# A step of a sparse-attention and MoE trunk: the sampled sequences' attention rebuilt on split products, and the first projections with 512-column matmuls

**Profile.** How to read it: one execution, slowest core, us unless ns; L and a number is a source line. 1 busy time by engine, 2 the same in 40 slices (tenths; PEclk the granted TensorE clock), 3 DMA queues, 4 the chain that set the end, 5 groups by cost and what they waited for, 6 DMA issues and landing times.

```text
span 2666.8 us, 33499 instructions
## 1 busy us (share of the span) xinstructions
PE 2221.2 (83%) x12663; PEld 1651.2 (62%) x12663; DVE 1275.7 (48%) x2026; ACT 987.2 (37%) x1276; POOL 217.3 (8%) x191
## 2 busy tenths in 40 slices
PE   7999999977999958888887067989907999999980
PEld 7999999974444335455554055645506888888870
DVE  4210323205666403232223682423327999999965
ACT  3111111102232313333332632113406877787752
POOL 0000000001222110000000001000021111111102
PEclk9999999978999979999998587989958999999995
DMA  4232433423000072333330316232209999999957
GB/s 159 96 126 61 148 108 126 155 74 133 12 5 9 4 300 109 161 135 135 135 135 9 131 37 197 85 136 102 96 25 401 414 416 413 415 410 412 416 197 299
DMA packets 108757, 462.52 MB, mean 173 GB/s; under 512 B 20784, under 2 KB 53472, under 8 KB 90776
## 3 DMA queue, kind: packets, MB, share of 16 engines
q1 hardware_dynamic: 73112, 321.68, 31.6%
q0 software_dynamic: 12448, 93.35, 8.5%
q10 hardware_dynamic: 23104, 46.20, 4.7%
HBM read 389.03 MB, written 79.05 MB: 176 GB/s over the span
## 4 chain that ended last, share of the span: by engine, by line
PE 73%; DVE 10%; DMA 6%; ACT 5%; issue 3%; POOL 1%; SPq 1%; ACTq 1%; DVEq 0%; POOLq 0%; PEldq 0%
PE ps L244 12%; PE ps L246 12%; PE ps L245 12%; PE ps L1436 9%; PE ps L2369 5%; PE ps L2294 4%; PE ps L1098 3%; PE ps L1080 2%; ACT arena L1578 2%; DMA arena<-in_rope 1%; PE ps L2788 1%; PE ps L1563 1%; DMA arena<-scratch_zT 1%; ACT arena L1596 1%; PE ps L1423 1%
## 5 line engine op out<-in xcount | busy, mean ns | idle before, releaser
L2920 DVE TENSOR_TENSOR e_low<-e_raw,e_high 128x2048 fp32r<-128x2048 f32 x192 | 430.8, 2287 | 55.6 <-ACT e_high L2858 55.6
L2858 ACT ACTIVATE e_high<-e_raw 128x2048 fp32r<-128x2048 f32 x192 | 356.7, 1911 | 18.9 <-ACT arena L2877 18.9
L1436 PE MATMUL ps<-arena 128*128 128x510 f32 (+1 forms) x512 | 230.8, 602 | 8.7 <-ACT arena L1578 8.7
L244 PE MATMUL ps<-e_high,e_x_high 128*128 128x512 f32 x512 | 203.3, 397 | 10.1 <-DVE e_low L2920 7.5
L246 PE MATMUL ps<-e_high,e_x_low 128*128 128x512 f32 x512 | 200.9, 392 | 0.0
L245 PE MATMUL ps<-e_low,e_x_high 128*128 128x512 f32 x512 | 200.6, 392 | 0.0
L244 PE MATMUL ps<-h_high,wc_high 128*128 128x352 f32 x576 | 187.1, 325 | 1.3 <-ACTq L602 1.3
L245 PE MATMUL ps<-h_low,wc_high 128*128 128x352 f32 x576 | 185.5, 322 | 0.0
L246 PE MATMUL ps<-h_high,wc_low 128*128 128x352 f32 x576 | 185.5, 322 | 0.0
L244 PE MATMUL ps<-w_high,h_high 128*128 128x256 f32 (+1 forms) x576 | 174.3, 303 | 7.8 <-DVE w_low L428 4.9
L245 PE MATMUL ps<-w_low,h_high 128*128 128x256 f32 (+1 forms) x576 | 173.1, 301 | 0.0
(11 more groups left out here) (526 smaller groups left out, 4054.5 us busy)
## 6 DMA issues: line engine op xcount, KB each, us to landing
e_raw<-in_w_gate SPq DMA_DIRECT2D x32, 2048.0 KB, 10.0
e_raw<-in_w_up SPq DMA_DIRECT2D x32, 2048.0 KB, 9.5
e_raw<-in_w_down SPq DMA_DIRECT2D x32, 2048.0 KB, 10.4
scratch_yb<-arena ACTq DMA_DIRECT2D x32, 512.0 KB, 10.7
scratch_zT<-arena ACTq DMA_DIRECT2D x24, 528.0 KB, 2.7
wc_raw<-in_w_cols SPq DMA_DIRECT2D x24, 512.0 KB, 5.6
arena<-in_x_all SPq DMA_DIRECT2D x18, 512.0 KB, 3.6
scratch_yb<-arena SPq DMA_DIRECT2D x16, 512.0 KB, 5.5
```

The lines of the kernel that those rows point to most:

```text
L244: nc.tensor.matmul(out, ah, bh, start=start, stop=False)
L1436: ins = nc.tensor.matmul(ps[:, 4 + c, 0:n], w1[:, c, m], turned_x[:, c, s2, KVH * part:KVH * part + n], start=(m == 0), stop=(m == 15))
L2858: nc.scalar.activation(high[m][:, c], raw[m][u][:, c], ACT.Copy).then_inc(high_ready[m], 1)
L2920: nc.vector.tensor_tensor(low[m][u][:, c], raw[m][u][:, c], high[m][:, c].bitcast(F32), ALU.subtract).then_inc(split_ready[m], 1)
```

**Starting point.**

| what | value |
|---|---|
| median of 3 runs | 2669.96 us (2669.7 to 2676.75) |
| the profiled execution's own time | 2668.67 us |
| its span | 2666.8 us |
| mean granted TensorE clock | 0.915 |
| PE busy | 2221.2 us, 83% |
| DVE busy | 1275.7 us, 48% |
| ACT busy | 987.2 us, 37% |
| stretch of `norm_rows` with matmuls, about | 19 to 267 us |
| stretch of `sample_stage`, about | 960 to 1472 us |

**Computes.**

```python
h = rmsnorm(x); z = h @ w_in                 # one combined projection
# sampled group, for each of the 8 sequences:
def compress_kv(kv, pe, w1, b1, w2, b2):     # rows of the paged cache, 16 rows to a chunk
    h_a = einsum('...nsckd,csdh->...nckh', ch, w1r[:, 0])      # first layer, both halves of the block
    h_b = einsum('...nsckd,csdh->...nckh', ch, w1r[:, 1])
    hid = gelu(h_a[..., :-1, :, :, :] + h_b[..., 1:, :, :, :] + c0)
    return einsum('...nckh,chd->...nckd', hid, w2) + b2        # 255 compressed keys and values
o_cmp, p_cmp = cmp_branch(...)               # attention over the compressed rows
idx, ok = select_blocks(p_cmp, ...)          # top 16 of 65 blocks by importance
o_s = sel_attend(...)                        # attention over the chosen blocks of 64 keys
o_w = shared_attend(...)                     # attention over the last 512 keys
# then HGRN2, merge, and a mixture of 32 experts with top-2 routing
```

**Change tried.**

1. `norm_rows`: matmuls of 512 columns (two groups of 256 side by side) in place of 256, with two pairs of PSUM banks in turn.
2. `columns_rotary`: the transposes of a token tile's queries and keys move to other places between the chunks.
3. `sample_stage`: compression's first layer becomes three fp32r products (weights rounded once, turned rows rounded per piece by ACT, the rest by DVE); two sequences are interleaved in a fixed schedule of 16 slots, where slot n of sequence b also holds a small step of sequence b or b - 1; the gather of compression rows is split in keys and values; Sigmoid becomes Tanh; queries are laid out once for all sequences.

```diff
 norm_rows
-            for c in range(C):
+            for c in range(W):                     # W = 2
                 if t == 0:
-                    pe.wait_ge(w_split, c + 1)
-                else:
-                    pe.wait_ge(evicted, C * (t - 1) + c + 1)
-                b = [part[:, c].rearrange("p (m n) -> p m n", m=KD) for part in (high, low)]
+                    pe.wait_ge(w_split, 2 * c + 2)
+                if t >= 2:
+                    pe.wait_ge(evicted, W * (t - 2) + c + 1)
+                b = [part[:, 2 * c:2 * c + 2].rearrange("p u (m n) -> p m u n", m=KD) for part in (high, low)]
+                out = ps[:, 4 + 2 * (t % 2) + c].rearrange("p (u n) -> p u n", u=2)
                 for m in range(KD):
-                    ins = split_matmul(nc, ps[:, 4 + c, 0:N], [part[:, m, t * P:(t + 1) * P] for part in hT],
+                    ins = split_matmul(nc, out, [part[:, m, t * P:(t + 1) * P] for part in hT],
                                        [part[:, m] for part in b], start=(m == 0), stop=(m == KD - 1))
 columns_rotary, TensorE
-        with pe.Fori(0, NT) as i:
-            chunk(i, 0)
...
-            chunk(i, 1)
...
+        def two_chunks(i, keys_of):
+            chunk(i, 0, (0,))
+            if keys_of is not None:
+                turn_keys(keys_of)
+            chunk(i, 0, (1, 2))
+            chunk(i, 1)
+
+        two_chunks(0, None)
+        turn_queries(0)
+        with pe.Fori(0, NT - 1) as i:
+            two_chunks(i + 1, i)
+            turn_queries(i + 1)
 sample_stage, TensorE
-            for s2 in pieces:
-                m = part * 8 + s2
-                ins = nc.tensor.matmul(ps[:, 4 + c, 0:n], w1[:, c, m], turned_x[:, c, s2, KVH * part:KVH * part + n],
-                                       start=(m == 0), stop=(m == 15))
+            pe.wait_ge(x_low, j + 1)
...
+            for part in range(2):
+                n = KVH * (CN - part)
+                ins = split_matmul(nc, ps[:, HID + c, 0:n], [a[c][:, part * UNIT + s2] for a in w1],
+                                   [a[:, j % NX, KVH * part:KVH * part + n] for a in (xh, xl)],
+                                   start=(s2 + part == 0), stop=(s2 + part == UNIT))
+            ins.then_inc(x_used, 1)
...
+        for b in range(NSEQ + 1):
+            for n in range(PIECES):                # PIECES = 16, LEAD = 3
+                j = PIECES * b + n
+                if b < NSEQ:
+                    if j + LEAD < NSEQ * PIECES:
+                        turn(j + LEAD)
+                    hidden(j)
+                if b:
+                    if n == 0:
+                        window_scores(b - 1)
...
+                    if n == 7:
+                        turn_probs(b - 1)
+                    if n == 10:
+                        fold_out(b - 1)
+                if b < NSEQ:
+                    if n >= 7:
+                        turn_keys(b, n - 7)
...
+                    if n == 15:
+                        same_heads(b)
+                        key_scores(b, 1)
+                if b and n == 9:
+                    values(b - 1)
 sample_stage, ScalarE and VectorE
+            nc.scalar.activation(xh[:, j % NX], ps[:, bank("x", j)], ACT.Copy).then_inc(x_high, 1)
+            nc.vector.tensor_tensor(xl[:, j % NX], ps[:, bank("x", j)], xh[:, j % NX].bitcast(F32), ALU.subtract
+                                    ).then_inc(x_low, 1)
-            nc.scalar.activation(t, t, ACT.Sigmoid, scale=2.0 * math.sqrt(2.0 / math.pi) * 0.044715
+            nc.scalar.activation(t, t, ACT.Tanh, scale=math.sqrt(2.0 / math.pi) * 0.044715).then_inc(tanh_ready, 1)
```

More of the change, by code:

```diff
@@ L90, in __init__ @@
                 self.attended[name] = places.enter_context(nc.sbuf_tensor(f"p_{name}", [P, words], F32R))
+        self.sampled = {}
+        with ExitStack() as places:
+            for name, words in (("w1_high0", 16 * P), ("w1_high1", 16 * P), ("w1_low0", 16 * P), ("w1_low1", 16 * P),
+                                ("x_high", 5 * 512), ("x_low", 5 * 512)):
+                self.sampled[name] = places.enter_context(nc.sbuf_tensor(f"s_{name}", [P, words], F32R))
         layouts = (
@@ L571, in tensor, with chunk @@
         before.banks_read(pe)
-        def chunk(i, u):
+        def chunk(i, u, thirds=range(N)):
             n = 2 * i + u
             pe.wait_ge(w_split, n + 3)
-            for t in range(N):
+            for t in thirds:
                 pe.wait_ge(copied, N * n + t + 1)
@@ L1308, in sample_stage @@
     SELW, ALLW = 2 * 512 + NNEW, 2 * 512 + P + 2 * NNEW
[L1309 to L1312, removed]
+    UNIT, LEAD, NX, HALF = 8, 3, 5, CHW // 2
+    PIECES = 2 * UNIT
+    w1 = [[shaped(k.sampled[f"w1_{part}{c}"][:, :], (16, P)) for c in range(2)] for part in ("high", "low")]
+    xh, xl = (shaped(k.sampled[f"x_{part}"][:, :], (NX, 512)) for part in ("high", "low"))
+    k.low = SAMPLED
+    kT = k.buf(KVH * 16 * P)
+    w1_raw = kT.rearrange("p (c j n) -> p c j n", c=2, j=16)
+    xc, xs_pair, xw = k.buf(2, 2, HALF), k.buf(2, 2, CHW), k.buf(4, KVW)
     w2, b2k, b2v = k.buf(2, HD), k.buf(1), k.buf(P)
@@ L1397, in gather @@
                 nc.gpsimd.indirect_dma_start(
[L1398 to L1402, removed]
+                    xc[:, c, half], None, d["cache_cmp"].rearrange("r (c n) -> (r c) n", c=2),
+                    bass.IndirectOffsetOnAxis(ap=chunk[:, c, at:at + 1].bitcast(I32), axis=0)).then_inc(xc_loaded[c], 16)
@@ L1403, in gpsimd, with slc_rows @@
+        def slc_rows(b):
+            for half in range(2):
+                at = 2 * b + half
+                nc.gpsimd.indirect_dma_start(
+                    xs_pair[:, b % 2, half], None, d["cache_slc"],
+                    bass.IndirectOffsetOnAxis(ap=chunk[:, 2, at:at + 1].bitcast(I32), axis=0)
+                ).then_inc(xs_loaded[b % 2], 16)
+        cmp_rows(0, 0)
+        cmp_rows(0, 1)
+        slc_rows(0)
         for b in range(1, NSEQ):
+            pool.wait_ge(x_turned, PIECES * (b - 1) + UNIT)
+            cmp_rows(b, 0)
@@ L1404, in gpsimd @@
             if b >= 2:
                 pool.wait_ge(pv_summed, b - 1)
[L1406 to L1410, removed]
+            slc_rows(b)
+            pool.wait_ge(x_turned, PIECES * b)
+            cmp_rows(b, 1)
     def tensor(pe):
-        def turn(b, c, pieces):
-            pe.wait_ge(xc_loaded, 32 * b + 32)
-            for s2 in pieces:
[L1416 to L1430, removed]
-                else:
-                    pe.wait_ge(imp_ready, b)
-            n = KVH * (CN - part)
-            for s2 in pieces:
-                m = part * 8 + s2
-                ins = nc.tensor.matmul(ps[:, 4 + c, 0:n], w1[:, c, m], turned_x[:, c, s2, KVH * part:KVH * part + n],
-                                       start=(m == 0), stop=(m == 15))
-            if part == 1:
-                ins.then_inc(hid_summed, 1)
@@ new lines, in turn, with hidden @@
+        def turn(j):
+            b, c, s2 = of(j)
+            if s2 == 0:
+                pe.wait_ge(xc_loaded[c], 32 * b + 32)
+            to = ps[:, bank_free("x", j)].rearrange("p (n h) -> p h n", h=KVH)
+            for h in range(KVH):
+                for half in range(2):
+                    at = (h * CSTR + 2 * s2) * HD
+                    ins = nc.tensor.transpose(to[:, h, half * P:(half + 1) * P], xc[:, c, half, at:at + P], ident)
+            ins.then_inc(x_turned, 1)
+        def hidden(j):
+            b, c, s2 = of(j)
+            if j == 0:
+                pe.wait_ge(w1_split, 2)
+            pe.wait_ge(x_low, j + 1)
+            if s2 == 0 and b:
+                pe.wait_ge(cubed, 2 * b + c - 1)
+            for part in range(2):
[4 more added lines that the diff above has]
+            ins.then_inc(x_used, 1)
+            if s2 == UNIT - 1:
+                pe.wait_ge(x_used, j + 1)
+                pe.sem_inc(hid_summed, 1)
@@ L1445, in keys_values @@
                 if c == 0:
-                    ins = nc.tensor.matmul(ps[h * HD:(h + 1) * HD, 6, 0:SCMP], w2[:, 0], mine, start=True, stop=True)
+                    ins = nc.tensor.matmul(SMALL[h * HD:(h + 1) * HD, 0:SCMP], w2[:, 0], mine, start=True, stop=True)
                 else:
@@ new lines, in turn_keys @@
+        def turn_keys(b, g):
+            if g == 0:
+                pe.wait_ge(xs_loaded[b % 2], 32 * (b // 2) + 32)
+            if g == 8:
+                pe.wait_ge(small_loaded, 48 * b + 48)
+            xs, to = xs_pair[:, b % 2], bank_free("keys", b, g)
+            for m in range(4):
+                n = 4 * g + m
+                keys = xw[:, m, 0:P] if g == 8 else xs[:, n // CSTR, n % CSTR * KVW:n % CSTR * KVW + P]
+                ins = nc.tensor.transpose(ps[:, to, m * P:(m + 1) * P], keys, ident)
+            ins.then_inc(keys_turned, 1)
@@ new lines, in scores_of_blocks, with turn_cmp_probs @@
+        def scores_of_blocks(b):
+            pe.wait_ge(ckT_ready, b + 1)
+            if b == 0:
+                pe.wait_ge(q_ready, 1)
```

(223 more changed lines are left out.)

390 lines of the change are left out of this document (181 added, 209 removed).

**After the run.** Faster: a run takes 4.5% less time than it did.

| | before | after |
|---|---|---|
| median | 2670.02 us (4 runs, 2669.7 to 2676.75) | 2553.04 us (4 runs, 2549.52 to 2555.46) |
| span of the profiled execution | 2666.8 us | 2547.7 us |
| sampled stage, landing of the store before it to landing of its own last store | 535.1 us | 417.0 us |

The ratio is 0.9549, 95% interval 0.9532 to 0.9566: 117 us faster, where 50 were predicted, and outside the range.

What follows compares the result with a forecast made beforehand. The prediction took TensorE to bound the kernel in both the norm part and the sampled stage. Its sum was 2670 - 75 - 4 + 28 = 2619 us, given as 2620 us with a range of 2596 to 2650.

Steps and rivals of the forecast that it cites:

- The first layer as 96 fp32r matmuls at 392 ns, plus 8.8 us per sequence: Sampled stage, compression's first layer: 32 float32 matmuls taking 28.8 us per sequence become 96 fp32r ones taking 37.6, plus 8.8.
- The norm part loses 79 us: Norm part: 864 matmuls of 256 columns (248.2 us) become 432 of 512 (169 us); minus 75 after a 4 us wait.
- The columns part can only win short waits, minus 4: Columns part of the projections: the moved transposes can only remove short waits, minus 4 us.
- The interleaving can win back at most the 7.5 idle microseconds, and the longer work uses them up: Sampled stage, per sequence: TensorE's work grows from 53.8 to 62.6 us against a 61.31 us period, using up 7.5 idle us.
- About 13 us of start and 18 at the end, 540 us against 512: Sampled stage's length: 501 us for eight sequences, 13 start, 8 steady waits, 18 end; 540 against 512, plus 28.

**Why the time fell by 117 us and not by 50.**

The main cause is the order of work in the sampled stage: TensorE no longer waits for small steps of the same sequence. The prediction had the gain in the other place. It forecast 2620 us from 2670, and 2553 were measured. It took 79 us from the projections, which ended only 9.9 us earlier, and expected the sampled stage to lose 28 us, where it won 118. These two errors, 69 and 146 us, have opposite signs, and so the forecast missed by only 67 us. That it had the direction right was luck: with the projections at their true worth and the stage as forecast, its sum would have named a slower kernel.

Two parts of the stage's change were run in all four combinations: the order of work (two sequences interleaved in 16 slots) and the product in compression's first layer (one plain float32 product, or three fp32r products). The stage's length in the traces:

| | plain product | three products |
|---|---|---|
| old order | 535.1 us | 508.1 us (rounded high parts only) |
| new order | 458.9 us | 417.0 us |

The new order alone takes away 76 us, the products alone 27, both together 118, which is practically all of the measured difference of 119 us between the spans. (The runs in the old order had the old projections, those in the new order the new ones; the changed stage took 417.0 us with either.) At either end of the table one thing changed at a time: with one plain product put back into the changed kernel it took 2590.19 us against 2553.04, and with three products put into the kernel before it took 2650.04 us against 2672.21. That last run leaves out the low parts and the work of making them, so its 27 us in the stage favour the products, if anything.

"New order" here is the whole schedule with what came along with it: the gather in two halves, the queries laid out once, and Tanh in place of Sigmoid. These were not run apart, so how the 76 us divide among them is not shown. Of Tanh the traces tell something: with Sigmoid ScalarE loaded an activation table 16 times in the stage, 1.28 us each, and with Tanh not once. But in 15 of the 16 cases ScalarE then still waited for its input from VectorE, 2.10 and 2.16 us in one sequence of the middle, so it is unlikely that these loads held anything up.

**"The first layer as 96 fp32r matmuls at 392 ns, plus 8.8 us per sequence": wrong, and the step that broke the prediction.** 392 ns is the length of a matmul's record. The next matmul starts 0.227 to 0.233 us after it. Three split products take 0.70 us in the sampled stage where one plain product took 0.88 us, so the sign was wrong. In place of 8.8 us more, a sequence takes 4.8 us less: with plain products in the new order one sequence takes 52.23 us, with split products 47.40. Leaving out one of the three products takes 7.4 us of work from TensorE per sequence, which is 32 products at 0.23 us. The plain product was priced from a busy time of one line (28.8 us per sequence, 0.90 each) and the fp32r product from another, but a plain product's two records stand under one line and are merged, while the three split products stand under three lines that overlap each other.

The Trainium skill, in "TensorE: Matmul & The Clock Gate", separates the two. Under "Single matmul latency" it has (398 + N) / 2.4 ns for a single bf16 matmul of N columns, which would be 379 ns for 512 columns. Under "Back-to-back issue gap" it gives two figures for the distance between starts: N / 2.4 + 2.5 ns, which it calls the isolated gap and which would be 216 ns, and about 131 ns per matmul of 512 columns for a sustained stream. The trace agrees in kind, with a record of 392 ns and a distance of 227 ns for fp32r; the distance is near the first figure, and no stream shown here reaches the second.

**"The norm part loses 79 us": wrong by the same step.** It added the busy times of three lines that overlap, 248.2 us before and 169 after. But two matmuls of 256 columns took 0.240 us from start to start, and one of 512 columns takes 0.227. The norm part ended 3.7 us earlier. The sum of 248.2 us seemed to fit a window of 248 us, but that window also contained the next part's 864 matmuls of 326 columns; its 1781 records are more than twice the 864 of the sum. The two mistakes confirmed each other.

**"The columns part can only win short waits, minus 4": right in kind, 2 us short.** TensorE had waited 6.6 us for the rotary step in nine places; after, none of these waits is left, and the part took 6.2 us less. With both old parts of the projections put back the kernel took 2558.53 us against 2553.04.

**"The interleaving can win back at most the 7.5 idle microseconds, and the longer work uses them up": wrong in what it allowed.** The idle time was rightly read. In the new order TensorE waits 0.7 us per sequence, so 6.8 came back. But more came with it: behind these waits the granted clock had been lower. The matmuls on the values ran 4.39 us at a mean clock of 0.66 before and 2.90 us at 1.00 after. With plain products in the new order the same matmuls took 2.91 us, so this belongs to the order and not to the products. The period's 13.9 us are made up so: 61.31 to 52.23 by the order (6.9 fewer idle us, and 2.2 us less for the same work, of which 1.5 are the matmuls on the values), 52.23 to 47.40 by the products.

**"About 13 us of start and 18 at the end, 540 us against 512": near in size, but set against the wrong stretch.** After the change, 18.9 us passed from the store before the stage to the first transpose, and the 27.6 us behind the last first-layer matmul held 14.0 us in which TensorE was not busy: 33 us in all against 31. But the 512 us of before begin at the first transpose and leave out 23.6 us of start, so the start was counted for the changed kernel alone. From store to store the stage had taken 535.1 us. The end of the stage in the kernel after:

```profile
1322.50:1350.10 27.60, 13.58 (x143) 9.42 (x143) 10.42 (x36) 5.33 (x12) 0.00 (x0) 0.71 0.01 1
```

What the sum put at nothing is that the ends get shorter. The time to the first transpose fell from 23.6 to 18.9 us: the keys' half of the rows is gathered by itself and lands after 6.96 us, where all of them had landed after 11.98. The time from the last first-layer matmul to the last store's landing fell from 39.8 to 27.6 us; there the last sequence's keys are turned and scored in the slots before. Together these are 17 of the 118 us. The steady part gave 101 (471.7 to 370.6 us from the first transpose to the last first-layer matmul).

**Why 27 and 76 make 118 and not 103.** In the old order the cheaper products took 4.1 us of work from TensorE per sequence, but it then reached the next gather too soon: it waited 12 us in six places for compression rows, where the kernel before had not waited once it was running. The new order gathers keys and values apart, each half as soon as its buffer has been turned, and there the same products save 42 us, with no wait for rows after the start. These 12 us are most of the 15 that the two parts gain together; what makes up the rest was not taken apart.

**What did not come.** The projections ended 9.9 us earlier, but the sampled stage began only 3.5 us earlier. The prompt's attention, in which nothing was changed, took 331 us and not 324. It is not an effect of the change: the changed kernel with one plain product, which has the same new projections, took 324.5 us there, and the kernel before with three products in its old order 331.2. In the traces the granted clock reached 1.00 some 15 us later in the one case than in the other.

**What to carry to other kernels.**

Price a stream of matmuls by the distance between their starts, from a timeline, or by the count in a window that holds nothing else; the mean of a record is a latency, and busy times of lines that alternate must not be added. Before pricing a reordering, sum the waits that recur in every round and look at the granted clock of the matmuls just behind them: here both came back together, 6.8 and 1.5 us per sequence. When a cheaper operation is put into an old order, look for the transfer that was just in time. And when a stage is compared with a sum, let both begin and end at the same events.

**What the runs showed that was not expected.**

Three fp32r matmuls of 512 columns (0.70 us from start to start) are cheaper than one plain float32 matmul of the same shape (0.88 us in the kernel before, 0.86 in the new order).

A stage that nothing touches has two lengths. The prompt's attention took 324.4, 331.1, 324.5, 331.2, 331.3 and 331.2 us in the six traces: the kernel before, the kernel after, the changed kernel with one plain product, the changed kernel with two of the three products, the kernel before with three products, and the changed kernel with the old projections. Here are the first, the second and the third of them, in windows that begin with the stage, in the order kernel before, kernel after, plain products in the new order:

```profile
612.13:936.68 324.55, 296.15 (x1640) 137.75 (x1640) 188.96 (x288) 92.32 (x107) 61.89 (x31) 0.94 0.10 34
```

```profile
602.02:933.20 331.18, 303.11 (x1640) 142.18 (x1640) 188.91 (x288) 92.31 (x107) 61.91 (x31) 0.92 0.10 34
```

```profile
604.30:928.90 324.60, 295.95 (x1640) 137.83 (x1640) 188.88 (x288) 92.25 (x107) 61.92 (x31) 0.94 0.10 34
```

Windows of 15 us near its beginning, in the kernel before and then in the kernel after, show where it splits:

```profile
627.00:642.00 15.00, 12.58 (x80) 7.16 (x80) 8.85 (x18) 1.19 (x2) 1.04 (x1) 0.76 0.62 247
```

```profile
617.00:632.00 15.00, 13.03 (x61) 7.62 (x61) 5.96 (x15) 1.02 (x1) 1.04 (x1) 0.50 0.60 241
```

The same 15 us into the stage, TensorE was busy 12.6 and 13.0 us, and had been granted a mean of 0.76 in one run and 0.50 (1.2 GHz throughout) in the other. In the next 15 us the means were 1.00 and 0.81, and from then on 1.00 in both over the following 135 us. What decides between the two was not tried. A difference of under 7 us between two kernels in one trace each is therefore no evidence for a cause.
